# Query chunks ahead of the gathers, experts signalled in two halves, the right output product first

**Trace summary.** The page is one execution under the profiler, slowest core; times in us unless marked ns, Lnnn a source line. Parts: engine busy times, 40 slices in busy tenths (PEclk is TensorE's granted clock), DMA queues, the critical chain, the costliest instruction groups (busy, mean ns, idle before and its releaser), DMA issues.

```text
span 1191.0 us, 13209 instructions
## 1 busy us (share of the span) xinstructions
PE 1055.9 (89%) x3792; PEld 663.2 (56%) x3792; DVE 808.8 (68%) x1678; ACT 613.6 (52%) x1347; POOL 323.5 (27%) x287
## 2 busy tenths in 40 slices
PE   6999999999999999988989988877768787878787
PEld 5788878888878877875445444423223332333232
DVE  4763667765555588878597786766776677667754
ACT  6464554554545466835554655445444444544353
POOL 1000000100000000024345544454545444544441
PEclk9999999999999999999989999999999998999999
DMA  8453337955625754629999999999999999999997
GB/s 318 143 187 131 124 124 241 315 177 185 200 91 177 249 190 150 206 100 418 416 421 421 421 421 422 422 420 421 421 422 412 408 423 422 422 421 422 422 414 290
DMA packets 95681, 369.49 MB, mean 310 GB/s; under 512 B 6593, under 2 KB 30153, under 8 KB 62993
## 3 DMA queue, kind: packets, MB, share of 16 engines
q0 software_dynamic: 38464, 273.46, 55.5%
q1 hardware_dynamic: 57168, 95.44, 24.1%
HBM read 367.81 MB, written 1.06 MB: 310 GB/s over the span
## 4 chain that ended last, share of the span: by engine, by line
PE 49%; DMA 21%; DVE 15%; issue 7%; POOL 4%; ACT 4%; POOLq 0%; DVEq 0%; SPq 0%; ACTq 0%
DMA uv_ring<-in_peer_uv,expert 21%; PE gemm L1592 11%; PE gemm L1594 11%; PE gemm L1593 11%; PE gemm L2001 10%; DVE uv_ring L1492 4%; POOL uv_ring L464 4%; PE trb L1586 2%; DVE w_lo L951 1%; PE mmb L1672 1%; DVE hit L1480 1%; DVE hit L1482 1%; DVE picked L1483 1%; ACT w_hi L513 1%; ACT diag L909 1%
## 5 line engine op out<-in xcount | busy, mean ns | idle before, releaser
L2001 PE MATMUL gemm<-uv_ring,diag 128*128 128x512 f32 x1024 | 494.2, 626 | 109.9 <-ACT diag L909 109.5
L1492 DVE CUSTOM_DVE_ANT_0 uv_ring<-uv_ring,xn 128x1024 f32<-128x1024 f32 x256 | 310.0, 1223 | 148.2 <-DMA uv_ring<-in_peer_uv,expert 147.8
L2001 PEld LDWEIGHTS gemm<-uv_ring,diag 128*128 128x128 f32 x1024 | 191.1, 197 | 388.2 <-ACT diag L909 214.7
L464 POOL DMA_INDIRECT uv_ring<-in_peer_uv,expert x256 | 306.7, 1198 | 334.5 <-PE gemm L2001 294.4
L951 DVE TENSOR_TENSOR w_lo<-raw,w_hi 128x1024 fp32r<-128x1024 f32 (+1 forms) x184 | 193.3, 1062 | 149.1 <-ACT w_hi L513 148.7
L513 ACT ACTIVATE w_hi<-raw 128x1024 fp32r<-128x1024 f32 (+1 forms) x184 | 168.6, 928 | 180.9 <-PE gemm L1594 178.3
L1592 PE MATMUL gemm<-w_hi,hT_hi 128*128 128x512 f32 (+1 forms) x592 | 243.3, 411 | 13.0 <-DVE w_lo L951 12.7
L1594 PE MATMUL gemm<-w_hi,hT_lo 128*128 128x512 f32 (+1 forms) x592 | 228.5, 386 | 0.0
L1593 PE MATMUL gemm<-w_lo,hT_hi 128*128 128x512 f32 (+1 forms) x592 | 228.3, 386 | 0.0
L903 ACT ACTIVATE hid_g<-hid,scales 128x1 f32<-128x1 f32 x256 | 75.0, 293 | 290.6 <-DVE hid L1492 288.9
L1592 PEld LDWEIGHTS gemm<-w_hi,hT_hi 128*128 128x128 f32 x592 | 111.9, 189 | 42.1 <-DVE w_lo L951 14.1
(11 more groups left out here) (244 smaller groups left out, 861.7 us busy)
## 6 DMA issues: line engine op xcount, KB each, us to landing
raw<-in_w_in SPq DMA_DIRECT2D x31, 1024.0 KB, 5.1
raw<-in_w_gate SPq DMA_DIRECT2D x22, 512.0 KB, 4.0
raw<-in_w_up SPq DMA_DIRECT2D x22, 512.0 KB, 4.9
raw<-in_w_down SPq DMA_DIRECT2D x22, 512.0 KB, 3.3
raw<-in_w_out SPq DMA_DIRECT2D x8, 1024.0 KB, 5.1
raw<-in_peer_w_query SPq DMA_DIRECT2D x8, 1024.0 KB, 5.1
uv_ring<-in_peer_uv,expert POOLq DMA_INDIRECT x258, 13.6
raw<-in_w_ret_o SPq DMA_DIRECT2D x4, 1024.0 KB, 5.1
```

The costliest lines, as they stand in the source:

```text
L464: nc.gpsimd.indirect_dma_start(out=uv_ring[k % RING][:, 0:width], out_offset=None, in_=peer_uv, in_offset=bass.IndirectOffsetOnAxis(ap=exp ...
L1492: V.tensor_tensor_reduce(out=u_row, in0=u_row, in1=xn[:, b, :], scale=1.0, scalar=0.0, op0=ALU.mult, op1=ALU.add, accum_out=hid[par][:, k: ...
L2001: last = nc.tensor.matmul(gemm[2 * b + n][:], diag[k % 4][:], uv_ring[k % RING][:, D + n * CHUNK:D + (n + 1) * CHUNK], start=(begin and k ...
```

**Starting point.**

| what | before |
|---|---|
| median time of three runs | 1193.6 us |
| the profiled execution: its own time, its span | 1192.74 us, 1191.0 us |
| busy in the span: PE, DVE, ACT, POOL | 1055.9, 808.8, 613.6, 323.5 us |
| first matmul of the span | at 9.22 us |
| matmuls on the chain at the start | one of 0.79 us, nine of 0.43 us, one of 0.33 us, then 0.23 us |
| first matmul of tile 1's output product | at 515.14 us |
| GpSimd's four subtractions (L453) | from 523.89 us, 5.63 us together |
| VectorE's `hit` product (L1482), twice | 1.41 us at 526.97 us, 0.43 us at 529.84 us |
| DMA share in 505-510, 510-515, 515-520, 520-525 us | 0.02, 0.00, 0.00, 0.00 |
| TensorE busy in 620-640 and 640-660 us | 20.00 and 19.93 of 20 us |
| last gather landed | at 1180.01 us |

**Reference program.**

```python
def peer_ffn(x, w_query, sub_keys, expert_u, expert_v):      # blocks of 128 tokens
    def block(xb):
        q = (xb @ w_query).reshape(128, 8, 2, 128)           # 8 heads
        sc = jnp.einsum('thpd,hpkd->thpk', q, sub_keys)
        s_top, i_top = lax.top_k(sc, 16)
        cand = s_top[:, :, 0, :, None] + s_top[:, :, 1, None, :]
        cand_idx = i_top[:, :, 0, :, None] * 128 + i_top[:, :, 1, None, :]
        best, pos = lax.top_k(cand.reshape(128, 8, 256), 16)
        eidx = jnp.take_along_axis(cand_idx.reshape(128, 8, 256), pos, axis=-1)
        g = jax.nn.softmax(best, axis=-1)
        u = jnp.take(expert_u, eidx, axis=0)
        h = jax.nn.gelu(jnp.einsum('thkd,td->thk', u, xb))
        vv = jnp.take(expert_v, eidx, axis=0)
        return jnp.einsum('thk,thkd->td', g * h, vv)
...
x = x + jnp.concatenate([a_out, b_out], axis=-1) @ w_out_2
x = x + peer_ffn(rms_norm_2(x, ln_ffn_g_2), peer_w_query_2, peer_sub_keys_2, peer_u_2, peer_v_2)
```

**Modification.** All four query chunks get memory of their own. Chunks 2 and 3 are loaded in quarters, chunk 2 into a new buffer and chunk 3 into the upper halves of the split buffers, as soon as the work there is done; GpSimd no longer subtracts, VectorE does. For head 0 of tile 0 the two top-16 searches run side by side, the best 8 experts are computed and signalled, and the other 8 follow later. Tile 1's right output product (`out2_b`) comes ahead of the left one, and the second half of query chunk 0 for tile 1 moves in among the rows of head 0. At the start the gains come in one load with the first columns of x, weights are loaded ahead of x, and 16 small matmuls run first. At the end, for the right half of the last tile, VectorE adds the last two rows instead of TensorE. The descriptor memory of GpSimd's DMAs is set to 4096.

```diff
@@ sync: loads
-            for half in range(2):
-                sp.wait_ge(first_lo_ready, 2 * half + 2)
-                sp.wait_ge(lo_ready, 4 * M_SECOND + 2 * half + 2)
-                load_query(2, half)
-            for half in range(2):
-                sp.wait_ge(lo_ready, 4 * (M_SECOND + 1) + 2 * half + 2)
-                load_query(3, half)
+            for q in range(4):
+                if q == 3:
+                    sp.wait_ge(mm_filled, MM["first_s"] + 1)
+                load_quarter(2, q, third_landed)
+            for q in range(4):
+                if q < 3:
+                    sp.wait_ge(w_used, 3 * (M_SECOND - 1) + q + 1)
+                else:
+                    sp.wait_ge(g_filled[1], RIGHT_FILLED)
+                load_quarter(3, q, fourth_landed)
@@ gpsimd
-            query_remainders(0, range(4))
...
                 if k == 0:
-                    pool.wait_ge(g_filled[1], C_OUT2 + 1)
+                    pool.wait_ge(g_filled[1], RIGHT_FILLED)
+                if k == 2:
+                    pool.wait_ge(g_filled[1], LEFT_FILLED)
                 if k == 6:
                     pool.wait_ge(g_filled[1], FILLED_FIRST)
+                if k == 8:
+                    pool.wait_ge(expert_ready, 2)
@@ vector
-            select(0, 0, scored(MM["first_s"]), part=(0,), loaded=True)
+            for bank, count in scored(MM["first_s"]):
+                dve.wait_ge(mm_out[bank], count)
+            both_halves(0)
             one_lo_columns("mixed_11", 1, 1)
-            select(0, 0, part=(1, 2, 3))
+            both_halves(1)
+            first_eight()
+            for q in range(4):
+                query_lo(0, q)

             out2_row(1, 0)
             out2_row(1, 1)
             one_lo_columns("norm4_01", 0, 1)
+            second_eight()
             one_lo_columns("norm4_11", 1, 1)
             variance("norm4", 1)
+            experts_of(0, 8, TOPK)
             peer_scale(1)
...
+            def first_eight():
+
+                me.settle()
+                me.put(V.tensor_copy(tk_ixf[:], tk_ix[:]))
+                me.put(V.tensor_tensor(cand[:].rearrange("p (i j) -> p i j", i=TOPK), tk_top[:, 0, :].unsqueeze(2).to_broadcast([P, TOPK, TOPK]),
+                                       tk_top[:, 1, :].unsqueeze(1).to_broadcast([P, TOPK, TOPK]), ALU.add))
+                me.settle()
+                dve.sem_inc(dve_held, 1)
+                me.put(V.max(best[0][:, 0:8], cand[:]))
+                me.settle()
+                dve.sem_inc(dve_held, 1)
+                me.link(V.max_index(pos[:, 0:8], best[0][:, 0:8], cand[:]))
+                experts_of(0, 0, 8)
@@ tensor
+            pe.wait_ge(ident_made, 1)
+            for n in range(WARM):
+                nc.tensor.matmul(trb[0][:, 0:P], ident[:], ident[:], start=True, stop=True)
             product_at(0, ready=first_columns)
...
-            out2_a(0, 1)
+            out2_b(0, 1)
             mixed_columns(1, 1)
             for q in range(1, 4):
+                out2_b(q, 1)
+            for q in range(4):
                 out2_a(q, 1)
-            for q in range(4):
-                out2_b(q, 1)
             for q in range(4):
                 second_part(q, 0)
...
             for q in range(4):
                 first_part(q, 1)
-            for q in range(4):
-                second_part(q, 1)
...
-            add_rows(0, 0, begin=True, after={3: turned(0, 1), 5: scored(0, 1), 7: part(1, 0, 0), 9: part(1, 1, 0), 11: part(1, 2, 0), 13: part(1, 3, 0),
-                                              15: turned(1, 0)})
+            add_rows(0, 0, begin=True, after={0: second(0), 1: second(1), 2: second(2), 3: second(3), 6: turned(0, 1), 7: part(1, 0, 0), 8: scored(0, 1),
+                                              9: part(1, 1, 0), 11: part(1, 2, 0), 13: part(1, 3, 0), 15: turned(1, 0)})
@@ vector, the end
+                right = x_sb[:, 1, CHUNK:D]
...
+                me.link(V.scalar_tensor_tensor(out=right, **weighed(APART)))
+                dve.wait_ge(row_free, RING + 2 * ROWS - 2)
+                me.link(V.tensor_tensor(right, gemm[3][:], right, ALU.add))
+                V.scalar_tensor_tensor(out=xn[:, 1, CHUNK:D], **weighed(APART + 1)).then_inc(out_ready, 1)
+                dve.wait_ge(half_added, 1)
+                V.tensor_tensor(xn[:, 1, 0:CHUNK], gemm[2][:], x_sb[:, 1, 0:CHUNK], ALU.add).then_inc(out_ready, 1)
@@ host
-    nc = bacc.Bacc("TRN2", target_bir_lowering=False, num_devices=1)
+    nc = bacc.Bacc("TRN2", target_bir_lowering=False, num_devices=1, dynamic_dma_scratch_size=4096)
```

More of the change, by code:

```diff
@@ L81, in two_block_kernel @@
     M_SECOND = C_OUT2 + 1
+    RIGHT_FILLED, LEFT_FILLED = C_OUT2 + 1, C_OUT2 + 2
     FILLED_FIRST, FILLED_SECOND = C_OUT2 + 3, C_OUT2 + 4
@@ L94, in two_block_kernel @@
     APART = TOPK - 2
+    WARM = 16
     ctx = ExitStack()
@@ L111, in two_block_kernel @@
         AT_SPARE = AT_ARENA + ARENA
-        SLAB = AT_SPARE + 2 * D
+        AT_LATE = AT_SPARE + 2 * D
+        AT_W = AT_LATE + 4096
+        SLAB = AT_W + 8192
         slab_at = nc.sbuf_base + (-nc.sbuf_base) % 32
@@ L120, in two_block_kernel @@
         x_sb = sb("x_sb", [P, TB, D])
-        xn = sb("xn", [P, TB, D])
+        gains_xT = sb("gains_xT", [P, G_COLS + TB * D])
+        gains = gains_xT[:, 0:G_COLS]
+        xn = gains_xT[:, G_COLS:G_COLS + TB * D].rearrange("p (b d) -> p b d", b=TB)
         hT = [sb("hT_hi", [P, KD, S], f32r), sb("hT_lo", [P, KD, S], f32r)]
-        w_split = [sb("w_hi", [P, 4, 1024], f32r), sb("w_lo", [P, 4, 1024], f32r)]
+        w_both = at("w_both", AT_W, [P, 2, 4, 1024], f32r)
+        w_split = [w_both[:, i] for i in range(2)]
+        last_raw = at("last_raw", AT_W, [P, 2, 4, 1024])
         raw = at("raw", AT_RAW, [P, 2, 2, 2048])
+        query_hi_at = at("query_hi", AT_RAW + 4096, [P, 4, 2, CHUNK], f32r)
+        late_raw = at("late_raw", AT_LATE, [P, 4, 2, CHUNK])
         uv_at = [AT_BIG + 2 * D * i for i in range(4)] + [AT_ARENA + 8192, AT_SPARE, AT_BIG + 10240, AT_ARENA + 2048]
@@ L163, in two_block_kernel @@
         ident = sb("ident", [P, P])
-        gains = sb("gains", [P, G_COLS])
         scales = sb("scales", [P, SC_COLS])
         xT = xn[:].rearrange("p a b -> p (a b)").rearrange("p (k t) -> p k t", k=KD)
-        neg_dist = sb("neg_dist", [P, 2 * P])
-        age = sb("age", [P, P])
-        q_pos = sb("q_pos", [P, P])
+        neg_dist = at("neg_dist", AT_LATE + 3072, [P, 2 * P])
+        age = at("age", AT_LATE + 3328, [P, P])
+        q_pos = at("q_pos", AT_LATE + 3456, [P, P])
         k_age = sb("k_age", [P, 1])
@@ L293, in query_raw @@
         def query_raw(n, q, cols):
+            if n == 2:
+                return late_raw[:, q]
+            if n == 3:
+                return last_raw[:, :, q, CHUNK:2 * CHUNK]
             return raw[:, (C_QUERY + n) % 2, q // 2, (q % 2) * 1024:(q % 2 + 1) * 1024].rearrange("p (k n) -> p k n", k=2)[:, :, cols]
@@ L319, in load_x @@
                 sp.dma_start(x_sb[:, b, :], x[0, b * P:(b + 1) * P, :]).then_inc(x_landed[b], 16)
-            sp.dma_start(gains[:], gain_cols).then_inc(gains_landed, 16)
             def load_xt(piece, k, n):
-                sp.dma_start(xT[:, k:k + n, :], x_t[:, k:k + n, :]).then_inc(xt_landed[piece], 16)
+                cols = slice(G_COLS + k * S if k else 0, G_COLS + (k + n) * S)
+                sp.dma_start(gains_xT[:, cols], x_t[:, cols]).then_inc(xt_landed[piece], 16)
             def load_first(k, landed):
-                sp.dma_start(raw[:, 0, 0, k * CHUNK:(k + 2) * CHUNK].rearrange("p (k n) -> p k n", k=2),
+                sp.dma_start(raw[:, 0, k // 4, (k % 4) * CHUNK:(k % 4 + 2) * CHUNK].rearrange("p (k n) -> p k n", k=2),
                              w_in[0].rearrange("(k p) n -> p k n", p=P)[:, k:k + 2, 0:CHUNK]).then_inc(landed, 16)
             load_xt(0, 0, 2)
-            load_first(0, w_first)
-            load_xt(1, 2, 6)
+            load_first(0, w_first[0])
+            load_xt(1, 2, 2)
             load_first(2, w_landed[0][0])
+            load_xt(2, 4, 4)
             def half_free(c, half):
@@ L361, in load_down @@
                                  w_down[0].rearrange("(k p) n -> p k n", p=P)[:, ds(kk + half, 1), :]).then_inc(w_landed[par][half], 16)
-            load(0, 0, w_in[0], 0, halves=(1,))
+            load_first(4, w_first[1])
+            load_first(6, w_landed[0][1])
+            load(1, 1, w_in[0], AK, width=256)
             for b in range(TB):
                 load_x(b)
-            load(1, 1, w_in[0], AK, width=256)
             with sp.Fori(0, 5) as i:
@@ L391, in load_query, with load_quarter @@
                              ).then_inc(w_landed[(C_QUERY + n) % 2][half], 16)
+            def load_quarter(n, q, quarter_landed):
+                sp.dma_start(query_raw(n, q, slice(0, CHUNK)),
+                             peer_w_query_2[0].rearrange("(k p) n -> p k n", p=P)[:, 2 * q:2 * q + 2, n * CHUNK:(n + 1) * CHUNK]
```

(105 more changed lines are left out.)

39 lines of the change are left out of this document (16 added, 23 removed).

**Predicted.** The DMA engines were taken to bound the kernel from about 530 to 1180 us. Bytes, an earlier first gather and the two ends made 18 us, less 2 us for the ring: 1177.5 us, between 1171 and 1186 us.

**Effect.** New time over old: 0.9951, so close to no change.

| | median | ratio to the kernel before, 95% interval |
|---|---|---|
| before | 1194.08 us (five runs, timed beside the changed kernel) | 1 |
| changed | 1188.22 us (1187.22 to 1188.76) | 0.9951 (0.9940 to 0.9962) |

The change makes the kernel faster by 5.9 us, little more than a third of the 16.1 us that were forecast; the time lies above the range. The profiled execution agrees: its span is 1185.5 us, 5.5 us less than the 1191.0 us of before.

The account below looks back on a forecast made before the run.

Parts of the forecast that it names:

- TensorE's unbroken chain: At the start, warm-up matmuls replace some of nine at 0.43 us: minus 1 to 2 us, carried by TensorE to 515 us.
- the ring: Expert gathers: rows must be freed about 15 us earlier relative to the stream, the eight-row ring covers 20 us; 2 us taken off.
- Bytes: Query loads in front of or among the gathers move to idle DMA time from 505 to 525 us: minus 8 us.
- The early signal: Before the first gather: eight experts, no second round, no GpSimd work; first signal near 524.5 us, right product ends earlier: minus 7 us.
- The tail: At the kernel's end, the 5.43 us of matmuls become about 4 us: minus 1.5 us.
- The way to a slower kernel: Smaller descriptor memory or ring leaves fewer gathers in flight, DMA share falls 1.01 to 0.96: plus 32 us, 1207 us; slower 0.05.

**Why the prediction missed.**

The prediction was 1177.5 us, from 1171 to 1186 us; the kernel took 1188.2 us, against 1194.1 us before. Its direction and its reading of what bounds the stage were right; two of its steps weren't, and one loss had no term in it.

**The main cause: slower matmuls, far from the edits.** The forecast let 1 to 2 us from the start reach the output product at 515 us, on "TensorE's unbroken chain". The start did give 2.2 us by 30 us, but the chain itself became slower, and the output product began 3.7 us late. Merging the gains into the transposed input made the tensor ahead of `hT` 128 bytes longer, and `hT` now starts 256 instead of 128 bytes past a multiple of 512. `hT` holds the transposed activations, the stationary operand of most products up to there, and with it in its new place matmuls of 512 columns follow each other every 232 instead of 227 ns. That is 5.9 us by 515 us, more than half of the shortfall. It is shown from both sides: with the start of `hT` put back to 128 bytes past such a multiple, and in the rest the changed kernel, it took 1182.05 us (0.9911 of before), inside the predicted range; with `hT` moved by 128 bytes, and the buffers behind it by 512, the kernel of before took 1199.36 us (1.0049).

The Trainium skill, page "TensorE: Matmul & The Clock Gate", section "Back-to-back issue gap", says that the spacing of matmuls in a real kernel is set by the weight load and the matmul together. The traces agree as far as they go: the place of the weights within 512 bytes changed, that of the moving operand did not, and the spacing went from 227 to 232 ns.

**The mis-sized term: the ring.** Gathered rows go into a ring of eight buffers, and for rows that must be freed earlier the forecast took off 2 us. In the trace of the changed kernel the ring costs 4.0 us, at 364 GB/s between 550 and 580 us against 420 later. Another 2.3 us are lost at 338 GB/s in the first 12 us of gathers, before any buffer has to be freed. For these the forecast had no term: it counted the full rate from the first gather on, as in the kernel before, which moved 412 GB/s in its first 12 us of gathers with query loads still running beside them. In a run whose first gather waited until the loads had ended, the first 12 us of gathers moved 313 GB/s; why gathers start slowly was not tested. The lead of the first gather was planned well and earned little, because the first dot product didn't move with it: it follows the output product by 24.4 us in the changed kernel and by 24.9 us before. VectorE must finish tile 1's normalisation first, now with the other eight experts in between, and then needs 22.7 us for dot products, head 1's selection and remainders to reach the ninth row, which had landed 9 us earlier. Eight rows last 20 us at the DMA rate, and then the engines run short. When the first gather was held back by 7.1 us the kernel lost only 2.6 us, and the rate between 550 and 580 us rose to 422 GB/s. The idle stretch of TensorE ahead of the first row is not what holds the rows: with its four moved steps put back there the kernel took 1188.77 us. VectorE does, in part: with 2 us of its remainders left out ahead of the ninth row, and 2 us more behind, the rate rose to 389 GB/s and the kernel took 1186.47 us, a gain at the edge of what the runs resolve. How the 2.2 us that are still lost at that rate come about, by the late first dot product or otherwise, stays open. The seventh gather's wait for its memory is not a part of it: the engines moved 425 GB/s between 540 and 550 us, while it waited and was issued.

**The other terms.**
- Bytes: the query loads that left the stream were to be worth 8 us. By rate times time, about 272.2 MB moved from the first gather to the last whole row before and 269.45 MB after; the difference of 2.75 MB is 6.5 us at 420 GB/s. Some 0.4 MB of the moved loads still ran after the first gather's issue.
- The early signal: 7 us forecast, 6.8 us measured (9.5 instead of 16.3 us from the output product to the first gather). In the kernel before, VectorE's product for `hit`, a step to the experts' numbers, took 1.41 us beside GpSimd's four subtractions, of 1.41 us each, and 0.43 us behind them; with eight experts and without the subtractions it takes 0.29 us. The Trainium skill, page "SBUF — State Buffer", section "Who interferes with whom", tells of a port pair that VectorE and GpSimd share under an exclusive lock; the slow and the fast rows agree with that.
- The tail: 1.5 us forecast, 1.6 us measured.
- The way to a slower kernel, fewer gathers in flight through the smaller descriptor memory, did not happen: the rate is 420 GB/s from 600 us on, and 422 GB/s even from 550 us when the first gather came later.

The sum in moments of the profiled executions: 2.2 us gained at the start, 5.9 lost on the way to the output product, 6.8 gained up to the first gather, 0.8 in the stream from the first gather to the last whole row (6.5 of bytes, less 5.7 of DMA time lost: by the same bytes and 420 GB/s the stretch loses 6.2 us where before it lost 0.5) and 1.6 in the tail make 5.5 us, the difference of the two spans.

**What to carry to other kernels.**

A change that resizes or reorders allocations also moves tensors it doesn't name: compare the spacing of untouched instructions, or their count in one stretch at equal busy time, before looking for the loss near the edit. In a stage that is bound by transfers, an earlier first transfer is worth no more than the buffers can hold until the first one is consumed; look up when the first consumer runs, and who it waits for, before the lead is counted. Idle time and a low clock on an engine cost nothing as long as another engine holds the same rows.

**What the runs showed of the hardware.**

Not expected: the start of the stationary operand of an fp32r matmul shows in the cadence. With `hT` 128 bytes past a multiple of 512 bytes, neighbouring matmuls of 512 columns start 227 ns apart, with 256 bytes past one 232 ns, in two kernels and in two parts of the partition; it is worth 6 us of 1190. Only these two positions were tried, so that 512 is the period is not shown. The moving operand started 128 bytes past such a multiple in all four kernels; whether the weights' own start counts, or how it lies to that of the moving operand, is not shown either, nor what happens in the memory.
